# Stick-breaking prompt attention: fp32 products, a bounded softplus, and the later keys' sums in PSUM

**Profiler page.** One profiled execution on the slowest core, in us unless ns is written; L12 is line 12 of the kernel. 1 busy time (PEld: TensorE's weight loads), 2 busy tenths in 40 slices (PEclk: granted clock), 3 DMA queues, 4 the chain that ended last, 5 costly groups with the idle time before them and its releaser, 6 DMA issues. The chain is left out here.

```text
span 1393.8 us, 18947 instructions; the slowest of 8 cores (1372.2 to 1393.8 us)
## 1 busy us (share of the span) xinstructions
PE 1127.1 (81%) x7057; PEld 997.4 (72%) x7057; DVE 748.7 (54%) x1349; ACT 611.5 (44%) x1106; POOL 345.4 (25%) x317
## 2 busy tenths in 40 slices
PE   1999799969999972788889569974836999389997
PEld 0999799868989862677779414334736888289996
DVE  4883111316545543799999517653472444156763
ACT  3442101314554553678777325533333544244443
POOL 3440000022111103556554447802003500000000
PEclk9999899989999995899999779996877999699999
DMA  6451122520220106441300387912733441464550
GB/s 150 102 142 49 64 89 75 178 85 20 97 92 32 62 16 152 103 99 32 84 1 5 73 305 239 301 64 42 134 86 84 117 93 24 117 220 141 167 177 33
DMA packets 124689, 144.38 MB, mean 104 GB/s; under 512 B 38822, under 2 KB 99750, under 8 KB 122294
## 3 DMA queue, kind: packets, MB, share of 16 engines
q1 hardware_dynamic: 112404, 97.46, 25.7%
q0 software_dynamic: 9216, 33.56, 7.3%
q10 hardware_dynamic: 2978, 12.16, 2.6%
HBM read 118.05 MB, written 25.09 MB: 103 GB/s over the span
## 5 line engine op out<-in xcount | busy, mean ns | idle before, releaser
L273 PE MATMUL projg_acc<-xh,projg_w_hi 128*128 128x412 f32 (+2 forms) x352 | 123.9, 352 | 11.1 <-POOL projg_w_lo L307 11.1
L275 PE MATMUL projg_acc<-xh,projg_w_lo 128*128 128x412 f32 (+2 forms) x352 | 121.8, 346 | 0.0
L274 PE MATMUL projg_acc<-xl,projg_w_hi 128*128 128x412 f32 (+2 forms) x352 | 121.7, 346 | 0.0
L736 POOL TENSOR_TENSOR pattn_acc<-pattn_acc,pattn_sp 128x528 f32<-128x528 f32 (+2 forms) x60 | 96.5, 1608 | 90.0 <-DVE pattn_sp L945 85.2
L307 POOL TENSOR_TENSOR projg_w_lo<-projg_w_raw,projg_w_hi 128x1024 fp32r<-128x1024 f32 x12 | 37.9, 3159 | 324.9 <-ACT projg_w_hi L303 324.9
L273 PE MATMUL proj_acc<-xh,proj_w_hi 128*128 128x412 f32 (+2 forms) x256 | 85.6, 334 | 12.4 <-DVE proj_w_lo L307 12.4
L1052 POOL DMA_INDIRECT sattn_kvp<-in_pool,sattn_index x64 | 78.7, 1230 | 48.0 <-issue 18.9
L779 PE MATMUL pattn_z<-pattn_sp,consts 128*128 128x264 f32 (+2 forms) x256 | 79.9, 395 | 8.6 <-DVE pattn_sp L948 8.6
L275 PE MATMUL proj_acc<-xh,proj_w_lo 128*128 128x412 f32 (+2 forms) x256 | 85.2, 333 | 0.0
L274 PE MATMUL proj_acc<-xl,proj_w_hi 128*128 128x412 f32 (+2 forms) x256 | 85.1, 333 | 0.0
L237 PE MATMUL rows_acc<-rows_hi,xh 128*128 128x260 f32 x272 | 79.0, 291 | 0.4 <-DVE rows_lo L250 0.4
(11 more groups left out here) (336 smaller groups left out, 3198.2 us busy)
## 6 DMA issues: line engine op xcount, KB each, us to landing
finish_w_raw<-in_w_finish SPq DMA_DIRECT2D x48, 512.0 KB, 3.9
tmp_gdn_kv<-projg_y ACTq DMA_DIRECT2D x8, 1028.0 KB, 5.3
proj_w_raw<-in_w_proj SPq DMA_DIRECT2D x16, 512.0 KB, 5.6
gdn_kv<-tmp_gdn_kv SPq DMA_DIRECT2D x16, 512.0 KB
rows_x<-in_x SPq DMA_DIRECT2D x15, 512.0 KB, 4.8
projg_w_raw<-in_w_gdn SPq DMA_DIRECT2D x12, 512.0 KB, 3.8
pattn_k_raw<-out_k SPq DMA_DIRECT2D x6, 1024.0 KB
out_vb<-rows_out SPq DMA_DIRECT2D x16, 260.0 KB, 4.7
```

Of the source, the lines that this page charges most:

```text
L273: pe.matmul(out, w_hi(c), x_hi(c), start=(c == 0), stop=False)
L274: pe.matmul(out, w_hi(c), x_lo(c), start=False, stop=False)
L275: mm = pe.matmul(out, w_lo(c), x_hi(c), start=False, stop=(c == KC - 1))
L736: ins = pool.tensor_tensor(acc[:, s % 3, :, d:], acc[:, (s - 1) % 3, :, d:], sp[:, s % 3, :, d:], ALU.add)
```

**Starting point.**

| what | value |
|---|---|
| time, median of 3 runs | 1402.45 us (1393.69 to 1416.37) |
| time of the profiled execution | 1395.6 us |
| its span on the slowest core, core 6 | 1393.8 us |
| busy in the whole span: PE, DVE, ACT, POOL | 81%, 54%, 44%, 25% |
| prompt attention, first score product to last product with the values | 540.9 to 782.9 us |
| busy in the 60 us from 600 to 660 us: PE, DVE, ACT, POOL | 51.88, 57.53, 46.67, 34.01 us |
| granted clock of TensorE in that stretch | 1.00 |

**Computes.**

```python
def stick_breaking_attention(q, k, v, bias, q_offset):
    ...
    def block(args):
        q_blk, start = args
        z = jnp.einsum('nqhd,nshd->nhqs', q_blk, kf) * scale + bf
        q_pos = q_offset + start + jnp.arange(qb)
        mask = key_pos[None, :] < q_pos[:, None]
        log_1m = jnp.where(mask, jax.nn.log_sigmoid(-z), 0.0)
        log_rest = lax.cumsum(log_1m, axis=3, reverse=True) - log_1m
        a = jnp.where(mask, jnp.exp(jax.nn.log_sigmoid(z) + log_rest), 0.0)
        return jnp.einsum('nhqs,nshd->nqhd', a, vf)
...
    o_a = stick_breaking_attention(q, keys, vals, sb_bias, q_offset).reshape(n, t, SB_WIDTH) * jax.nn.silu(sb_z)
```

**Patch.** The products with the values are done once in fp32 instead of three times in fp32r; the two heads write the two halves of PSUM's partitions, so `v` and `a` are no longer split. The softplus is `max(ln(1 + min(exp(z), 2^36)), z)`: ScalarE has Exp and Ln instead of Abs, Exp and Ln, and VectorE takes the minimum between them. ScalarE's order is now Exp of step s, `weigh` of step s - 1, Ln of step s. The sum of later blocks is taken by TensorE, with a stationary matrix of 32 columns of ones for each head, and accumulated in PSUM over the pair; VectorE copies it to SBUF, and `carry` subtracts it through 32 rows of -1/32 for each head. GpSimd keeps only the copies of the keys.

```diff
-        minus = st.sb("minus", [P, P])
-        t, sp, acc, a = (st.sb(s, [P, n, 2, WQ]) for s, n in (("t", 2), ("sp", 3), ("acc", 3), ("a", 4)))
-        a_hi, a_lo = (st.sb(s, [P, 4, 2, WQ], F32R) for s in ("a_hi", "a_lo"))
+        minus = st.sb("minus", [2 * 32, P])
+        col_ones = st.sb("col_ones", [P, 32])
+        t, sp, a = (st.sb(s, [P, n, 2, WQ]) for s, n in (("t", 3), ("sp", 3), ("a", 4)))
+        later = st.sb("later", [2 * 32, 2, WQ])
...
-        out = st.psum("out", [SBD, 2, 512])
+        out = st.psum("out", [P, 512])
+        total = st.psum("total", [2 * 32, 512])
...
@@ GpSimd: add_up(s) is gone @@
...
@@ TensorE @@
             def carry(s):
...
-                    if d < WQ:
-                        pe.wait_ge(summed, s)
-                        mm = pe.matmul(z[:, s % 3, h, d:WQ], minus[:], acc[:, (s - 1) % 3, h, d:], start=False,
+                if d < WQ:
+                    pe.wait_ge(summed, s)
+                    for h in range(2):
+                        rows = slice(h * 32, (h + 1) * 32)
+                        mm = pe.matmul(z[:, s % 3, h, d:WQ], minus[rows], later[rows, (s - 1) % 2, d:], start=False,
                                        stop=True, skip_group_check=True)
                 mm.then_inc(carried, 1)
+
+            def sum_block(s):
+                i, _, c, _, _ = where(s)
+                if s:
+                    pe.wait_ge(summed, s)
+                for h in range(2):
+                    mm = pe.matmul(total[h * 32:(h + 1) * 32, c:WQ], col_ones[:], sp[:, s % 3, h, c:],
+                                   start=(s % NB == 0), stop=True, skip_group_check=True)
+                mm.then_inc(block_summed, 1)
 
             def apply(s):
...
-                pe.wait_ge(a_split, s + 1)
+                pe.wait_ge(weights, s + 1)
                 for h in range(2):
-                    vs = slice(h * SBD, (h + 1) * SBD)
-                    for m, (v_, a_) in enumerate(((v_hi, a_hi), (v_lo, a_hi), (v_hi, a_lo))):
-                        mm = pe.matmul(out[:, h, c:WQ], v_[:, i % 2, kb, vs], a_[:, s % 4, h, c:],
-                                       start=(first and m == 0), stop=(last and m == 2), skip_group_check=True)
+                    half = slice(h * SBD, (h + 1) * SBD)
+                    mm = pe.matmul(out[half, c:WQ], v[:, i % 2, kb, half], a[:, s % 4, h, c:],
+                                   start=first, stop=last, skip_group_check=True)
                 mm.then_inc(used, 1)
 
-            for s in range(N + 4):
+            for s in range(N + 3):
                 if s < N:
                     score(s)
-                if s >= 4:
-                    apply(s - 4)
+                if s >= 3:
+                    apply(s - 3)
                 if 1 <= s < N + 1:
                     carry(s - 1)
+                    sum_block(s - 1)
...
@@ ScalarE @@
+            def take_logs(s):
+                _, _, c, _, _ = where(s)
+                act.wait_ge(bounded, s + 1)
+                nc.scalar.activation(t[:, s % 3, :, c:], t[:, s % 3, :, c:], ACT.Ln, bias=1.0).then_inc(logs, 1)
+
             for s in range(N + 1):
                 if s < N:
...
-                    nc.scalar.activation(t_s, z[:, s % 3, :, c:WQ], ACT.Abs).then_inc(absolute, 1)
-                    act.wait_ge(absolute, s + 1)
-                    nc.scalar.activation(t_s, t_s, ACT.Exp, scale=-1.0).then_inc(shrunk, 1)
-                    act.wait_ge(shrunk, s + 1)
-                    nc.scalar.activation(t_s, t_s, ACT.Ln, bias=1.0).then_inc(logs, 1)
+                    nc.scalar.activation(t[:, s % 3, :, c:], z[:, s % 3, :, c:WQ], ACT.Exp).then_inc(grown, 1)
+                if s >= 1:
+                    weigh(s - 1)
+                if s < N:
+                    take_logs(s)
                     for i, what in prepared(s):
                         prepare(i, *what)
-                if s >= 1:
-                    weigh(s - 1)
...
@@ VectorE @@
-            def split_a(s):
...
+            def bound(s):
+                _, _, c, _, _ = where(s)
+                dve.wait_ge(grown, s + 1)
+                dve.tensor_scalar(t[:, s % 3, :, c:], t[:, s % 3, :, c:], MOST, None, ALU.min).then_inc(bounded, 1)
...
+            def keep_total(s):
+                _, _, c, _, _ = where(s)
+                dve.wait_ge(block_summed, s + 1)
+                dve.tensor_copy(later[:, s % 2, c:], total[:, c:WQ]).then_inc(summed, 1)
+
+            bound(0)
+            for s in range(N + 3):
                 if s < N:
...
-                    ins = dve.scalar_tensor_tensor(sp_s, z[:, s % 3, :, c:WQ], 0.0, t[:, s % 2, :, c:], ALU.max, ALU.add)
+                    ins = dve.scalar_tensor_tensor(sp_s, t[:, s % 3, :, c:], 0.0, z[:, s % 3, :, c:WQ], ALU.max, ALU.max)
...
                     ins.then_inc(plus, 1)
+                if s >= NB + 2 and (s - 2) % NB == 0:
+                    gate_pair((s - 2) // NB - 1)
+                if s + 1 < N:
+                    bound(s + 1)
+                if s < N:
+                    keep_total(s)
+                if s < N:
                     for i, what in prepared(s):
                         prepare(i, *what)
-                if 2 <= s < N + 2:
-                    split_a(s - 2)
```

More of the change, by code:

```diff
@@ L593, in join_halves @@
     return -1.0 * (k // 32 == 1 - c // 32).astype(np.float32)
+MOST = 2.0 ** 36
 def prompt_attention(nc, name, k_dram, vb_dram, win_dram, bias_dram, consts, mix):
@@ L610, in prompt_attention @@
         k_raw = st.sb("k_raw", [P, 2, SEQ])
-        v_raw = st.sb("v_raw", [P, NB, P])
-        gate = st.sb("gate", [SBD, 2, 2, WQ])
+        v = st.sb("v", [P, 2, NB, P])
+        gate = st.sb("gate", [P, 2, WQ])
         k_pair = st.sb("k_pair", [P, 4, SEQ], F32R)
@@ L616, in prompt_attention @@
         q_low = st.sb("q_low", [DB, 4, WQ], F32R)
-        v_hi, v_lo = (st.sb(s, [P, 2, NB, P], F32R) for s in ("v_hi", "v_lo"))
         bias, bias_lo, bias_pair = (st.sb(s, [DB, SBH]) for s in ("bias", "bias_lo", "bias_pair"))
@@ L621, in prompt_attention @@
         ident, suffix, earlier, masked = (consts[s] for s in ("ident", "suffix", "earlier", "not_earlier"))
-        minus = st.sb("minus", [P, P])
-        t, sp, acc, a = (st.sb(s, [P, n, 2, WQ]) for s, n in (("t", 2), ("sp", 3), ("acc", 3), ("a", 4)))
-        a_hi, a_lo = (st.sb(s, [P, 4, 2, WQ], F32R) for s in ("a_hi", "a_lo"))
-        o = st.sb("o", [SBD, 2, 2, WQ])
+        minus = st.sb("minus", [2 * 32, P])
+        col_ones = st.sb("col_ones", [P, 32])
+        t, sp, a = (st.sb(s, [P, n, 2, WQ]) for s, n in (("t", 3), ("sp", 3), ("a", 4)))
+        later = st.sb("later", [2 * 32, 2, WQ])
+        o = st.sb("o", [P, 2, WQ])
         z = st.psum("z", [P, 3, 2, 512])
-        out = st.psum("out", [SBD, 2, 512])
+        out = st.psum("out", [P, 512])
+        total = st.psum("total", [2 * 32, 512])
         bias_in, const_set = st.sem("bias_in"), st.sem("const_set")
-        q_in, k_first_in, k_in, v_in = (st.sem(s) for s in ("q_in", "k_first_in", "k_in", "v_in"))
+        q_in, k_first_in, k_in = (st.sem(s) for s in ("q_in", "k_first_in", "k_in"))
+        v_in = [st.sem(f"v_in{b}") for b in range(2)]
         gate_in = [st.sem(f"gate_in{b}") for b in range(2)]
[L631 to L634, removed]
+        q_rounded, k_rounded, k_high_set = (st.sem(s) for s in ("q_rounded", "k_rounded", "k_high_set"))
+        q_split, k_split = (st.sem(s) for s in ("q_split", "k_split"))
+        scores, grown, bounded, logs = (st.sem(s) for s in ("scores", "grown", "bounded", "logs"))
         plus, summed, carried, weights = (st.sem(s) for s in ("plus", "summed", "carried", "weights"))
-        a_rounded, a_split, used, gated = (st.sem(s) for s in ("a_rounded", "a_split", "used", "gated"))
+        block_summed = st.sem("block_summed")
+        used, gated = (st.sem(s) for s in ("used", "gated"))
         stored = [st.sem(f"stored{b}") for b in range(2)]
@@ L646, in where @@
             return i, kb, c, d, c - at
-        NEXT = [[("k", n, h)] for n in range(PARTS) for h in range(2)] + [[("v", n)] for n in range(PARTS)]
-        NEXT[-PARTS].append(("q",))
+        NEXT = [[("k", n, h)] for n in range(PARTS) for h in range(2)] + [[("q",)], [], [], []]
         FIRST_NEXT = NB - len(NEXT)
@@ L653, in prompt_attention @@
         columns = lambda n: slice((PARTS - 1 - n) * SEQ // PARTS, (PARTS - n) * SEQ // PARTS)
-        blocks = lambda n: slice((PARTS - 1 - n) * NB // PARTS, (PARTS - n) * NB // PARTS)
         new_part = lambda s: (s % (NB // PARTS) == 0, s % NB // (NB // PARTS))
@@ L661, in prepared @@
             if i == 0 and at + 1 < PARTS:
-                return [(0, ("k", at + 1, 0)), (0, ("k", at + 1, 1)), (0, ("v", at + 1))]
+                return [(0, ("k", at + 1, 0)), (0, ("k", at + 1, 1))]
             return [(i + 1, what) for what in NEXT[at - FIRST_NEXT]] if i + 1 < NPAIR and at >= FIRST_NEXT else []
@@ L670, in high_copied @@
```

(77 more changed lines are left out.)

**Effect.** Slower: a run takes 5.1% more time than it did.

| | before | changed |
|---|---|---|
| time, median of 10 runs each | 1413.73 us (1393.1 to 1460.72) | 1476.62 us (1464.35 to 1522.78) |
| ratio to the kernel before, 95% interval | | 1.051 (1.045 to 1.058), slower |
| core 3: span, mean granted clock | 1382.4 us, 0.920 | 1452.0 us, 0.902 |
| core 3: first to last start of the first function of a step | 550.3 to 777.7, 227.4 us | 539.4 to 846.1, 306.7 us |

In some runs of every kernel the cores of one die are slower at a lower clock, so ratios are taken from the undisturbed runs alone, and the profiled execution of the changed kernel (1491.8 us), which has one die disturbed, is read on core 3, on the other die, unless another core is named. On core 3 the stage starts 10.9 us earlier and ends 68.4 us later, which is nearly the whole of the 69.6 us by which the span grew.

What follows compares the result with a forecast made beforehand. The prediction took instruction order, a closed loop of one step, to bound prompt attention: 10 us for slower steps plus 11 for key splits, less 4 at the start, about 17 us slower, giving 1416 us, between 1386 and 1446.

Steps and rivals of the forecast that it cites:

- a closed loop of one step: Prompt attention: `carry`, `weigh`, Ln, softplus maximum, `carry` sum to 3.9 us a step, 3.5 to 3.7 if 32-row products overlap.
- VectorE's split of keys: In some 27 steps it stands between the sums' copy and the next maximum, adding about 0.4 us each, 11 us.
- the two heads' narrow fp32 products overlap about by half: On TensorE: 4.1 us a step if narrow products run one by one, about 3.4 if they half overlap.
- 64 x 0.15 = 10 us more: Prompt attention's 64 steps: 3.75 us each, against 3.60 before, taken as 10 us more in all.
- the start gives 4 us back: At the start of prompt attention, which no longer waits for the values: 4 us back.
- emptying VectorE and GpSimd does not set the pace: VectorE loses both splits of `a`, gains a minimum and small copy; GpSimd empties; neither sets the pace afterwards.

**Why the prediction was wrong.**

It said 1416 us, about 1.2% slower, and between 1386 and 1446 us; the kernel took 1476.6 us, 5.1% slower, outside the range.

**The main cause** is the order of two engines' programs. The change put ScalarE's Ln of a step behind the `weigh` of the step before, and VectorE's copy of the running sums ahead of the next step's maximum. Both `weigh` and the copy wait for TensorE's products of the step before, so each closes a loop that lets only one step run at a time. With these two orders undone and all the rest of the change kept, the kernel took 1404.8 us, 0.998 (0.993 to 1.004) of the kernel before, instead of 1.051. The size of the loss also hung on the added sums on TensorE: with the orders as changed and the sums back on GpSimd it was 1.030.

**That a closed loop of one step (`carry`, `weigh`, Ln, maximum, `carry`) would set the pace, 3.5 to 3.9 us: right for the steps without keys to split.** At the full clock they took 3.78 us, and 3.59 with both loops open. In steps that split keys the longer loop was the other one, through VectorE's copy, at 4.35 us.

**That VectorE's split of keys adds 0.4 us in some 27 steps: right in kind.** It added 0.57 (4.35 against 3.78), through the loop by way of the copy. With VectorE's order moved alone, all steps at the full clock fell to 3.78; with ScalarE's order put back alone, steps without keys fell to 3.59 and those with keys stayed at 4.35.

**That the two heads' narrow fp32 products overlap about by half: right.** A full fp32 product follows the one before it by 0.44 us (641.92 to 642.36 us in the kernel before, core 6); the two narrow ones of a pair take 0.57 to 0.65 us together. The Trainium skill, "TensorE: Matmul & The Clock Gate", Part 3 (packing small matmuls), has matmuls in different row or column groups run concurrently, and "TensorEngine Tiling (Array Packing)", Key Properties, has a change of the tiling mode drain the engine; the trace agrees with the first: a pair costs one product and 0.13 to 0.21 us more. It fits the second without showing it: the weight load stands idle for 0.34 us where a new kind of product begins, while the products themselves show no gap.

**The step that failed: "64 x 0.15 = 10 us more", the new step of 3.75 less the old one of 3.60.** The new step was a bare one, the old one was the whole stage divided by its steps. In the 3.60 are a step of 12 us at the start, one of 5.5 to 7.2 us at the turn to each new pair, and the steps that split keys; a bare step before took 3.00 us. The same kind of step is to be compared: 3.78 against 3.00, and 4.35 against 3.5 to 3.9. With that, slower steps alone come to an estimated 44 us on core 3 (a pair with keys 67.8 us against 57.6, the last pair, as read at the full clock on core 1, 58.0 against 44.8), not the 21 of the prediction (10 for the loop and 11 for the keys).

**A term that was missing: TensorE's clock.** The prediction took it as full throughout. In the changed kernel it fell to 1.2 GHz (a granted clock of 0.50) in stretches: in the first pair; at the end of a pair, where `carry` waits 1.73 us for VectorE to split the queries behind the copy; and at a pair's start, where the first product with the values waits 1.40 us (core 3, 780.52) until VectorE, held up behind its maximum, has multiplied the last pair's output with its gate. A step then took 6.52 us, and the last pair 78.2 us on core 3 instead of the 58.0 of core 1. With the slower first pair this is the other 35 us. With both orders undone the clock held on every core behind the first pair, where every step took 2.7 to 4.0 us; so the falls there came with the waits of the loops. Not every such wait brought one: behind 1.42 us at the last pair's start on core 7 of the changed kernel the clock stayed at 1.00. The falls in the first pair need no loop: with both orders undone core 7 still took three steps of 6.52 us there.

**That the start gives 4 us back: wrong in effect.** The first function did start 11 us earlier on core 3 (539.4 against 550.3), but the first pair then took 88.8 us against 66.6.

**That emptying VectorE and GpSimd does not set the pace: right.** VectorE stood idle for 164.8 us waiting for TensorE's sums (core 5), and GpSimd was busy for 1.82 us of 20 (core 3, 740 to 760 us). What set the pace was where `weigh` and VectorE's copy stand, not how full the engines are.

**What to carry to other kernels.**

Walk the program order of each engine for a result that returns from TensorE ahead of work that TensorE needs next: one such instruction turns an overlapped pipeline into one step at a time, and a second one can hide behind it, so that undoing one alone brings little back: here 1.062 and 1.037 with one undone, 0.998 with both. When an estimate is a difference of paces, take both from the same kind of step, at one clock, never one from a stage's length divided by its steps. And price a new wait on TensorE twice, by its length and by the slower steps that follow if the clock falls.

**What the runs showed of the hardware.**

Once at half clock, TensorE could stay there for some 40 us while it was busy all the time: core 3 of the changed kernel shows 20.00 us busy in 20 (800 to 820 us) at 0.50, and core 6, with VectorE's order moved alone, the same from 640 to 660 us:

```profile
640.00:660.00 20.00, 20.00 (x63) 9.77 (x64) 5.80 (x11) 6.28 (x11) 1.22 (x2) 0.50 0.00 0
```

The Trainium skill, "TensorE: Matmul & The Clock Gate", Part 1, has activity release the throttle; in these stretches TensorE was busy throughout and it was not released, and the measurement decides. With both orders undone the same shows in the first pair (core 7, 580 to 600 us: 20.00 us busy, 0.50). Half of TensorE's time in a step goes to products of 32 rows, 32 columns or 64 columns (0.64, 0.57 and 0.59 of 3.59 us). With the 32-row and 32-column ones replaced by full ones (the sums back on GpSimd) the falls lasted a step or two, though the wait at a pair's start was longer (2.15 us, core 3). Whether the narrow products are the reason is open: no run changes them alone.

VectorE's minimum on 128x528 took 0.43 us alone and 0.99 to 1.37 us beside GpSimd's addition of the same size (sums on GpSimd, both orders undone, core 6). In both of these cases it ended 0.3 us behind the addition: at 680.75 us behind 680.45, and at 684.34 behind 684.05.
